# Expert tiles of 32 rows in four column groups, gate and up in one product, and another order of the tile's steps

## Chip, cores and metric

One core of one Trainium2 chip runs the whole program. The metric is device time in microseconds (us); lower is better. Engines: PE is TensorE (PEld its weight loads, PEldq and PEq its sequencer), DVE is VectorE, ACT is ScalarE, POOL is GpSimd, SP is SyncE, which issues most DMAs.

## What is computed

One layer of a diffusion backbone for 128 context tokens and 256 latent tokens, D = 1024, all in f32: modulation, attention and Fourier mixing, and then a hierarchical mixture of experts. The change touches the last part:

```python
g_top_p, g_top_i = lax.top_k(g_prob, 1)                 # best of 4 groups
e_top_l, e_top_i = lax.top_k(e_sel, TOP_K_EXPERTS)      # best 2 of its 4 experts
combine = jnp.sum(jax.nn.one_hot(expert_idx, N_EXPERTS) * e_w[..., None], axis=1)
a = jnp.einsum('nd,edf->nef', t, w_gate)                # 16 experts, 1024 x 512 each
u = jnp.einsum('nd,edf->nef', t, w_up)
act = jax.nn.silu(a) * u * combine[..., None]
y = jnp.einsum('nef,efd->nd', act, w_down)              # 512 x 1024 each
```

384 tokens choose two experts each, 768 rows in all. With the reference's inputs the 16 experts get 33, 12, 5, 22, 35, 52, 87, 36, 81, 46, 42, 27, 55, 37, 114 and 84 rows.

## The kernel before

The program is written engine by engine, each with its own order and semaphores. The first half (modulation, projections, attention, output projection, router logits) ends near 395 us. DVE then ranks the tokens and gives each chosen (token, expert) pair a slot; an expert's slots begin at a multiple of SLOTS = 64, so the experts make 1 tile each but for experts 6, 8, 14 and 15, which make 2: 20 tiles. A table `tab` in SBUF holds each expert's number of tiles, its first tile, and two more sums; every engine reads it at run time (`routed`, L378 to L381) and branches on it. POOL scatters the rows of h2 to a DRAM buffer `slots` (L616), SP loads them tile by tile to `xg` (L522), results go back to `slots` (L555), and at the end POOL gathers each token's two results (L622).

A tile of 64 rows goes through these steps:

- `rows_T` (L927 to L933): PE transposes the rows, four transposes of 128 x 128; ACT copies them to `xeT` (L1515).
- gate, then up (L947): for each of 8 slices of D and each of 2 column groups of PE a product of 64 rows by 256 columns; group g does half of the 512 columns. Gate lands in bank 0, up in bank 4.
- ACT takes exp(-gate) (L1519) as soon as gate is there, while up runs; DVE adds 1, takes the reciprocal and multiplies by gate and by up (L1316 to L1323).
- `between()`: the transposes of the next tile's rows, ahead of the wait for the activations.
- two transposes of the activations (L953), ACT copies them (L1522), and down runs (L961): four slices by 2 groups, 64 rows by 512 columns.
- DVE copies the result to `ye` (L1327), SP stores it with two DMAs (L555).

PE's `expert()` reads three numbers of the table (L380, L381, L967), does the first tile, branches on a second (L990) and on more (L992), and has a loop for those. It stands three times in a loop over 15 experts (L998), once for each set of weight buffers, and a fourth time behind it for expert 15. Weights come in three pieces of 2 MB (gate, up, down) for each expert, in three sets of buffers; SP refills a set when the expert that used it is done, in `expert()` of the SP block: it waits for the last up (`t_u`), loads the rows, gate and up of the expert three further on, waits for and stores the results, and loads the next down.

Of the kernel before, what the change touches and what calls it, by code (L numbers as in the profile page):

```python
# [54 lines left out]
C_RC, C_RS, C_DESC, C_STEP, C_EARLIER, C_IOTA = 1792, 1824, 1856, 1860, 1866, 2122  # L55
NCON = 2186


def constants():
# [6 lines left out]
    t[:, C_STEP:C_STEP + 6] = np.array([-1] + [SLOTS * k for k in range(1, MAX_TILES)])[None, :]  # L66
# [18 lines left out]
    t[:, C_IOTA:C_IOTA + SLOTS] = np.arange(SLOTS)[None, :]  # L85
# [110 lines left out]
def program(nc, a):  # L196
    ctx = ExitStack()
    with ctx:
# [18 lines left out]
        tri, steps6 = con[:, C_TRI:C_TRI + P], con[:, C_STEP:C_STEP + 6]  # L217
        iota = con[:, C_IOTA:C_IOTA + SLOTS]
# [50 lines left out]
        xg = work[:, 0:3072].rearrange("p (s j n) -> p s j n", s=ESLOTS, j=2)  # L269
        xeT = work[:, 3072:3584].rearrange("p (i g s) -> p i g s", i=4, g=2)  # L270
        eg = work[:, 3584:3840]
        tile0 = work[:, 3584:3776].rearrange("p (t n) -> p t n", t=NT)
        actv = work[:, 3840:4096]
        actT = work[:, 4096:4352].rearrange("p (j g s) -> p j g s", j=2, g=2)

        ye = hT[:, :, :].rearrange("p a b -> p (a b)").rearrange("p (s n) -> p s n", n=512)
# [35 lines left out]
        over = rtake(NE * 6, "p (e k) -> p e k", e=NE)  # L312
# [28 lines left out]
        t_g, t_u, t_xeTp, t_xeTs = map(sem, ("t_gate", "t_up", "t_xeT_psum", "t_xeT_sbuf"))  # L341
# [36 lines left out]
        def routed(eng, e):  # L378

            return (eng.value_load(tab[0:1, bass.ds(16 + e, 1)], min_val=0, max_val=ALL_TILES),  # L380
                    eng.value_load(tab[0:1, bass.ds(e, 1)], min_val=1, max_val=MAX_TILES))  # L381

# [3 lines left out]
        def _(sp):  # L386
# [41 lines left out]
            wd = a["w_exp_down"][0].rearrange("e (g p j) n -> p e g (j n)", g=2, p=P)  # L428
# [7 lines left out]
            def load_down(e, s):  # L436
                sp.dma_start(piece(3 * s + 2).rearrange("p (g m) -> p g m", g=2), wd[:, e]).then_inc(d_dn[s], 16)
# [27 lines left out]
            cuts = [parts * q // 4 for q in range(5)]  # L465
            for q, done in enumerate(d_y0 + [d_ymore]):
                sp.dma_start(slots[cuts[q] * P:cuts[q + 1] * P, :].rearrange("(c p) n -> p c n", p=P),
                             yTt[:, 0:D].unsqueeze(1).to_broadcast([P, cuts[q + 1] - cuts[q], D])).then_inc(done, 16)
# [44 lines left out]
            load_gate(2, 2)  # L513

            def rows(t):
                t = nc.s_assert_within(t, 0, ALL_TILES - 1, skip_runtime_bounds_check_because=
                                       "16 experts' counts, 768 in all, are at most 28 tiles")
                return sp.snap(t * SLOTS)

            def load_tile(row, s, j, done):  # L520

                sp.dma_start(xg[:, s, j, :], slots[bass.ds(row, SLOTS), :].rearrange("s (g n) -> (s g) n", g=2)).then_inc(done, 16)  # L522

            def count_only(s, dst):

                sp.dma_start(dst[0:1, :], a["const_table"][0:1, 0:512]).then_inc(d_xg[s], 16)

            def second(first, tiles, s, spare):
                with sp.If(tiles > 1):
                    load_tile(rows(first + 1), s, 1, d_xg[s])  # L530
                with sp.If(tiles < 2):
                    count_only(s, spare)

            def load_rows(row, first, tiles, s):

                load_tile(row, s, 0, d_xg[s])
                second(first, tiles, s, xg[:, s, 1, :])
# [3 lines left out]
            load_up(2, 2)  # L541

            second(*routed(sp, 0), 0, yTt[:, 512:1024])
            first, tiles = routed(sp, 1)
            load_rows(rows(first), first, tiles, 1)
            load_down(2, 2)
            first, tiles = routed(sp, 2)
            load_rows(rows(first), first, tiles, 2)
            count_only(0, yTt[:, 0:512])

            def store(T2, row, buf, done):

                sp.wait_ge(t_ye, T2)
                for g in range(2):
                    sp.dma_start(slots[bass.ds(row, SLOTS), g * 512:(g + 1) * 512], ye[SLOTS * g:SLOTS * (g + 1), buf, :]).then_inc(done, 16)  # L555

            def results(e, s, first, tiles):
                store(sp.snap(first + 2), rows(first), s, d_y0[s])
                with sp.If(tiles > 1):
                    store(sp.snap(first + 3), rows(first + 1), ESLOTS, d_ymore)  # L560
                    with sp.If(tiles > 2):
                        with sp.Fori(2, tiles) as j:
                            row = rows(first + j)
                            load_tile(row, s, 1, d_xmore)
                            store(sp.snap(first + j + 2), row, ESLOTS, d_ymore)

            def expert(e, s):
                first, tiles = routed(sp, e)
                next_first, next_tiles = routed(sp, e + ESLOTS)
                next_row, last = rows(next_first), sp.snap(first + tiles)  # L570

                def refill():

                    load_rows(next_row, next_first, next_tiles, s)
                    load_gate(e + ESLOTS, s)
                    load_up(e + ESLOTS, s)

                with sp.If(tiles < 3):
                    sp.wait_ge(t_u, last)
                    refill()  # L580
# [1002 lines left out]
```

## Time and profile before

| | us |
|---|---|
| median of 3 runs | 713.4 (712.14 to 714.58) |
| the profiled execution | 714.72, span 712.8 |
| PE busy | 606.8 |
| DVE, ACT, POOL busy | 263.9, 109.3, 14.4 |
| first gate of the experts | 414.0 |
| all results stored | 690.1 |

A row of a group of instructions names line, engine, operation, what is written from what, shapes and count, then the busy time, the mean length of one in ns, and the engine's idle time ahead of it with what ended it. "Issue" means that nothing in the profile explains the idle time. In a line's own listing the three numbers are the shortest, median and longest in ns.

### The profile page before, as it was taken

To read this page: it belongs to the slowest core of one execution; us is meant where nothing else is said; L and a number is where in the kernel's file an instruction comes from. 1 tells how busy PE (TensorE), PEld (TensorE's weight loads), DVE (VectorE), ACT (ScalarE), POOL (GpSimd) and SP (SyncE) were. 2 spreads that over 40 slices of the span, in tenths; PEclk is the share of its full clock that TensorE was granted. 3 is DMA by queue.
4 is the path that set the end of the run, shared out by engine and by line. 5 is a ranking of instruction groups with operands and counts; after the bars stand their busy time and mean duration, and the time that the engine had idled before them with its cause. 6 is when DMAs were issued, how large, how long until landed. Compare 5 with 4: busy or idle time off the path is not lost.

```text
span 712.8 us, 9073 instructions
## 1 busy us (share of the span) xinstructions
PE 606.8 (85%) x3069; PEld 334.4 (47%) x3070; DVE 263.9 (37%) x574; ACT 109.3 (15%) x286; POOL 14.4 (2%) x20
## 2 busy tenths in 40 slices
PE   2699998889999999999998477777899999999940
PEld 2145554444555555555445244444464545455510
DVE  2110124685575555523183512222132322323226
ACT  3011123233222222100023010000001010101001
POOL 1000000000000000000000200000000000000011
PEclk9889999999999999999998798999899999999985
DMA  8998177002716251910947689999988999999225
GB/s 321 406 368 317 47 250 311 0 7 112 287 67 254 102 227 41 400 41 20 325 191 305 268 330 389 394 390 424 416 337 320 427 335 427 424 420 423 76 64 221
DMA packets 36460, 186.84 MB, mean 262 GB/s; under 512 B 5746, under 2 KB 6286, under 8 KB 25027
## 3 DMA queue, kind: packets, MB, share of 16 engines
q1 hardware_dynamic: 34690, 180.00, 64.0%
q0 software_dynamic: 1728, 6.29, 2.4%
q8 instruction: 26, 0.43, 0.2%
q14 instruction: 16, 0.12, 0.0%
HBM read 168.27 MB, written 18.01 MB: 261 GB/s over the span
## 4 chain that ended last, share of the span: by engine, by line
PE 45%; issue 40%; DVE 6%; DMA 4%; ACT 2%; DVEq 1%; POOL 1%; SPq 1%; POOLq 0%; ACTq 0%
PE bank L812 11%; PE bank L881 6%; DMA big<-in_w_mod 3%; PE bank L675 3%; PE bank L677 3%; PE bank L866 3%; PE bank L868 3%; PE bank L645 3%; PE bank L784 2%; PE bank L834 2%; PE bank L676 2%; PE bank L709 1%; PE bank L758 1%; PE bank L822 1%; DVEq L1009 1%
## 5 line engine op out<-in xcount | busy, mean ns | idle before, releaser
L947 PE MATMUL bank<-big,work 128*64 128x256 f32 x1280 | 152.0, 399 | 21.2 <-issue 21.2
L947 PEld LDWEIGHTS bank<-big,work 128*64 128x64 f32 x1280 | 101.9, 144 | 76.7 <-issue 39.5
L812 PE MATMUL bank<-hT,big 128*128 128x384 f32 x256 | 87.0, 488 | 1.7 <-ACT big L1448 1.7
L961 PE MATMUL bank<-big,work 128*64 128x512 f32 x320 | 73.1, 598 | 12.8 <-ACT work L1522 12.8
L812 PEld LDWEIGHTS bank<-hT,big 128*128 128x128 f32 x256 | 47.8, 190 | 36.1 <-ACT big L1448 3.6
L1327 DVE COPY hT<-bank 128x512 f32<-128x512 f32 x20 | 13.8, 692 | 98.3 <-PE bank L961 98.3
L961 PEld LDWEIGHTS bank<-big,work 128*64 128x64 f32 x320 | 22.2, 137 | 50.8 <-issue 38.5
L881 PE MATMUL bank<-big 128*128 128x512 f32 x96 | 41.4, 592 | 0.0
L1160 DVE RECIPROCAL big<-big 128x384 f32<-128x384 f32 x16 | 40.8, 2553 | 1.2
L1316 DVE TENSOR_SCALAR work<-work 128x256 f32<-128x256 f32 x20 | 5.9, 295 | 94.6 <-ACT work L1519 94.6
L1318 DVE RECIPROCAL work<-work 128x256 f32<-128x256 f32 x20 | 35.1, 1753 | 1.7 <-issue 0.4
L1519 ACT ACTIVATE work<-bank 128x256 f32<-128x256 f32 x20 | 7.7, 384 | 173.2 <-PE bank L947 173.2
L881 PEld LDWEIGHTS bank<-big 128*128 128x128 f32 x96 | 18.3, 190 | 22.7 <-issue 22.2
L645 PE MATMUL bank<-big 128*32 128x512 f32 x192 | 24.8, 645 | 4.6 <-DMA big<-in_w_mod 4.6
L675 PE MATMUL bank<-big,hT 128*128 128x512 f32 x48 | 26.3, 632 | 2.1 <-DVE hT L1054 2.1
L1137 DVE TENSOR_REDUCE small<-bank 128x1 f32<-128x384 f32 (+1 forms) x24 | 11.2, 466 | 39.4 <-PE bank L784 39.2
L677 PE MATMUL bank<-big,hT 128*128 128x512 f32 x48 | 25.4, 612 | 0.0
L1515 ACT ACTIVATE work<-bank 128x512 f32<-128x512 f32 x20 | 11.9, 597 | 70.5 <-PE bank L932 70.5
L866 PE MATMUL bank<-big 128*128 128x384 f32 x64 | 22.1, 488 | 0.7 <-DVE big L1164 0.7
L1463 ACT ACTIVATE big<-bank,small 128x384 f32<-128x384 f32 (+1 forms) x24 | 12.2, 509 | 47.6 <-DVE small L1139 47.6
L1063 DVE TENSOR_SCALAR small<-small 128x2 f32<-128x2 f32 x3 | 0.5, 170 | 50.7 <-ACT small L1368 50.7
L784 PE MATMUL bank<-big 96*128 96x384 f32 (+1 forms) x48 | 18.2, 463 | 1.2 <-ACT big L1426 1.2
(199 smaller groups left out, 585.0 us busy)
## 6 DMA issues: line engine op xcount, KB each, us to landing
big<-in_w_exp_gate SPq DMA_DIRECT2D x16, 2048.0 KB, 12.3
big<-in_w_exp_up SPq DMA_DIRECT2D x16, 2048.0 KB, 15.5
big<-in_w_exp_down SPq DMA_DIRECT2D x16, 2048.0 KB, 16.0
big<-in_w_mod SPq DMA_DIRECT2D x12, 2048.0 KB, 12.0
big<-in_w_in SPq DMA_DIRECT2D x4, 2048.0 KB, 15.9
slots<-yTt SPq DMA_DIRECT2D x3, 2048.0 KB, 20.8
slots<-hT SPq DMA_DIRECT2D x40, 128.0 KB, 12.0
work<-slots SPq DMA_DIRECT2D x19, 256.0 KB
```

The lines of the kernel that those rows point to most:

```text
L645: i = mm(bank[32 * g:32 * g + 32, :], (c32_late if j else c32)[:, k, :], rpiece((f"mod{j}", q), 2048)[:, k % 2, 512 * g:512 * g + 512], st ...
L675: mm(B[b][:, :], lhs, w[:, 0:512], start=(k == 0), stop=(k == KC - 1))
L677: i = mm(B[7 if t == 0 else b + 2][:, :], lhs, w[:, 800:1312], start=(k == 0), stop=(k == KC - 1))
L784: mm(B[1 + u % 2][:, 0:kn], qT[0:QKH, h, t * P:(t + 1) * P], kT[0:QKH, h, k0:k0 + kn], start=True, stop=True).then_inc(*PE.mark(f"S {u}"))
L812: i = mm(bank[:, 0:NTOK], w[:, k, c0:c0 + P], hT[:, k, :], start=(k == 0), stop=(k == KC - 1))
L866: mm(B[1 + c % 2][:, 0:NTOK], wa[:, k, c * P:(c + 1) * P], oT[:, k, :], start=(k == 0), stop=(k == 3))
L868: i = mm(B[3 + c % 2][:, 0:NTOK], (wf_a[:, k, :] if k < 3 else wf_b)[:, c * P:(c + 1) * P], yT[:, k, :], start=(k == 0), stop=(k == 3))
L881: i = mm(B[OB[t][half]][:, :], uT[:, k, t * P:(t + 1) * P], w, start=(k == 0), stop=(k == KC - 1))
L947: i = mm(B[4 * w][SLOTS * g:SLOTS * (g + 1), 0:256], xeT[:, k % 4, k // 4, :], wgu[:, w, k, g * 256:(g + 1) * 256], start=(k == 0), stop=( ...
L961: i = mm(B[1][SLOTS * g:SLOTS * (g + 1), :], actT[:, f % 2, f // 2, :], wdn[:, f, g * 512:(g + 1) * 512], start=(f == 0), stop=(f == 3))
L1160: nc.vector.reciprocal(gates[:, c, :], gates[:, c, :])
L1318: nc.vector.reciprocal(eg, eg)
```

## The change

- SLOTS is 32: the same routing makes 33 tiles (2, 1, 1, 1, 2, 2, 3, 2, 3, 2, 2, 1, 2, 2, 4 and 3). PE works with four column groups, CG = 4. A group takes 128 columns of gate and the same 128 of up as one product of 256 columns (L941 of the new file), so a tile has 32 products, in bank 0 alone. Exp and DVE's chain work on 128 columns instead of 256, behind the whole product. Down has 16 products of 256 columns (L953), rows need two transposes and activations one (L928, L960).
- The order on PE: gate and up of tile T+1, transposed rows of T+2, down of T, transpose of the activations of T+1. It goes across experts, so `expert()` begins with the second tile of its expert and ends with the first one of the next, for which it reads one more number (L1008).
- `expert()` has the code for second, third and fourth tile one behind the other, then the loop for more, then the next expert's first tile.
- Rows are loaded in pairs of tiles; the PE gather at the start makes two tiles of expert 0 instead of one.
- Results are stored by ACT (four DMAs of 32 x 256) instead of SP (two of 64 x 512). SP refills gate and up behind `t_gu` of the last tile, and down behind `t_y`.
- Up and down of expert 2 are loaded behind the step "logT 2", ahead of the scatter. Zeroing `slots` takes seven DMAs and 5.5 MB instead of four and 7.5 MB.

The core of the diff:

```diff
-SLOTS = 64
+SLOTS = 32
+CG = P // SLOTS
+PAIRS = 2
@@ PE
-                for w in range(2):
-                    for k in range(KC):
-                        for g in range(2):
-                            i = mm(B[4 * w][SLOTS * g:SLOTS * (g + 1), 0:256], xeT[:, k % 4, k // 4, :], wgu[:, w, k, g * 256:(g + 1) * 256],
-                                   start=(k == 0), stop=(k == KC - 1))
-                    i.then_inc(t_u if w else t_g, 1)
-                between()
+                for k in range(KC):
+                    for g in range(CG):
+                        i = mm(B[0][SLOTS * g:SLOTS * (g + 1), 0:256], xeT[:, k % 2, k // 2, :], wgu[:, :, k, g * P:(g + 1) * P],
+                               start=(k == 0), stop=(k == KC - 1))
+                i.then_inc(t_gu, 1)
...
+                def tile(m, next_rows):
+
+                    gate_up(pe.snap(first + (m + 1)), s, gu)
+                    next_rows()
+                    down(pe.snap(first + m), s, dn)
+                    act_T(pe.snap(first + (m + 1)))
...
                 with pe.If(tiles > 1):
-                    tile(pe.snap(first + 2), s, (n_gu, n_dn), after_second)
+                    tile(1, lambda: rows_after(2))
                     with pe.If(tiles > 2):
...
+                        tile(2, lambda: rows_after(3))
+                        with pe.If(tiles > 3):
+                            tile(3, rows_after_pairs)
+                            with pe.If(tiles > 4):
+                                with pe.Fori(4, tiles) as j:
+                                    rows_T(s, 3, (d_xmore, pe.snap((more + j) * 16 - 48)))
+                                    tile(j, lambda: None)
+                                next_expert()
...
+                tiles1 = pe.value_load(tab[0:1, bass.ds(e + 1, 1)], min_val=1, max_val=MAX_TILES)
+                T1 = pe.snap(first + tiles + 1)
+                gate_up(T1, s1, times(n1, 32))
+                with pe.If(tiles1 > 1):
+                    rows_T(s1, 1, (d_xg[s1], times(n1, 32)))
+                with pe.If(tiles1 < 2):
+                    rows_T(s2, 0, (d_xg[s2], times(n2, 32)))
+                down(pe.snap(first + tiles), s, dn)
+                act_T(T1)
@@ ACT
+            def store(t, buf, done):
+
+                act.wait_ge(t_ye, act.snap(t + 2))
+                row = tile_row(act, t)
+                for g in range(CG):
+                    act.dma_start(slots[bass.ds(row, SLOTS), g * 256:(g + 1) * 256], ye[SLOTS * g:SLOTS * (g + 1), buf, :]).then_inc(done, 16)
```

How this moves instructions. On PE, before, at the change from one expert to the next (the jump L990 leads to the reads): the down's matmuls stand ahead of the branch and the reads.

```order
307 L981 UNCONDITIONAL_BRANCH
308 L953 MATMUL bank<-con,work 128x128 x2
309 L961 MATMUL bank<-big,work 64x512 x8
310 L990 COMPARE_AND_BRANCH
...
331 L380 TENSOR_LOAD tab
332 L380 ISA x2
333 L381 ISA
334 L381 TENSOR_LOAD tab
335 L381 ISA x2
336 L967 ISA
337 L967 TENSOR_LOAD tab
338 L967 ISA x2
```

The same place on PE in the changed kernel (L953 is down, L960 the transpose of the activations, L382, L383 and L968 the three reads, L994 the branch on a second tile):

```order
327 L949 REGISTER_ALU
328 L953 MATMUL bank<-big,work 32x256 x16
329 L960 MATMUL bank<-con,work 128x128
330 L382 ISA
331 L382 TENSOR_LOAD tab
332 L382 ISA x2
333 L383 TENSOR_LOAD tab
334 L383 ISA x2
335 L968 ISA
336 L968 TENSOR_LOAD tab
337 L968 ISA x2
338 L994 COMPARE_AND_BRANCH
```

The reads stood behind eight down products and now stand behind one transpose. In the whole program PE has 403 rows before and 521 now; its loop over experts is rows 250 to 373 before and rows 259 to 467 now.

On ACT, before, two tiles of an expert are exp, row copy and activation copy with nothing between them but a branch:

```order
216 L1519 ACTIVATE work<-bank 128x256
217 L1514 REGISTER_ALU
218 L1515 ACTIVATE work<-bank 128x512
219 L1522 ACTIVATE work<-bank 128x256
220 L1540 COMPARE_AND_BRANCH
221 L1519 ACTIVATE work<-bank 128x256
```

and now four stores stand between the activation copy of a tile (L1568) and the next exp (L1563):

```order
297 L1563 ACTIVATE work<-bank 128x128
298 L1557 REGISTER_ALU
299 L1558 ACTIVATE work<-bank 128x256
300 L1568 ACTIVATE work<-bank 128x128
301 L1575 ISA
302 L1575 DMA slots<-hT 32x256
303 L1575 ISA
304 L1575 DMA slots<-hT 32x256
305 L1575 ISA
306 L1575 DMA slots<-hT 32x256
307 L1575 ISA
308 L1575 DMA slots<-hT 32x256
```

The stores came from SP's queue to ACT's and are those of the tile before.

## Rows read from the trace of the kernel before

**Rows 1.** The page, part 1: busy us, share of the span, instructions.

```profile
PE 606.8 (85%) x3069; PEld 334.4 (47%) x3070; DVE 263.9 (37%) x574; ACT 109.3 (15%) x286; POOL 14.4 (2%) x20
```

**Rows 2.** Busy time by stretch; behind POOL the granted clock, DMA share, GB/s.

```profile
430.00:520.00 90.00, 70.83 (x468) 40.62 (x470) 17.91 (x25) 6.58 (x16) 0.00 (x0) 0.89 1.01 406
520.00:590.00 70.00, 66.09 (x492) 37.20 (x490) 21.46 (x30) 7.23 (x18) 0.00 (x0) 1.00 0.90 354
...
660.00:690.40 30.40, 24.60 (x178) 12.53 (x174) 8.03 (x12) 2.02 (x5) 0.00 (x0) 1.00 0.18 48
```

**Rows 3.** Groups of instructions by line and shape.

```profile
L947 PE MATMUL bank<-big,work 128*64 128x256 f32 x1280 | 152.0, 399 | 21.2 <-issue 21.2
...
L932 PE MATMUL bank<-con,work 128*128 128x128 f32 x80 | 13.1, 287 | 1.1 <-ACT work L1504 0.7 <-DMA work<-in_const_table 0.4
```

**Rows 4.** Timeline of a warm tile: start us, us, engine, line, [idle before].

```profile
597.69 3.65 PE L961 MATMUL bank<-big,work 128*64 128x512 f32 x16 [0.60 <-ACT work L1522]
...
600.89 6.90 PEld L947 LDWEIGHTS bank<-big,work 128*64 128x64 f32 x64 [0.43 <-issue]
...
604.85 0.38 ACT L1519 ACTIVATE work<-bank 128x256 f32<-128x256 f32 x1 [7.21 <-PE bank L947]
605.26 0.29 DVE L1316 TENSOR_SCALAR work<-work 128x256 f32<-128x256 f32 x1 [3.11 <-ACT work L1519]
605.63 1.75 DVE L1318 RECIPROCAL work<-work 128x256 f32<-128x256 f32 x1
607.46 0.42 DVE L1320 TENSOR_TENSOR work<-work,bank 128x256 f32<-128x256 f32 x1
...
609.80 3.65 PE L961 MATMUL bank<-big,work 128*64 128x512 f32 x16 [0.58 <-ACT work L1522]
```

**Rows 5.** Timeline, the first downs and gates.

```profile
414.00 8.81 PE L947 MATMUL bank<-big,work 128*64 128x256 f32 x64 [3.91 <-issue]
...
425.02 0.23 PEld L961 LDWEIGHTS bank<-big,work 128*64 128x64 f32 x4 [1.14 <-issue]
...
433.14 9.71 PE L947 MATMUL bank<-big,work 128*64 128x256 f32 x64 [4.44 <-issue]
...
465.72 7.13 PE L947 MATMUL bank<-big,work 128*64 128x256 f32 x64
```

**Rows 6.** PE's branches L990, in 420 to 500 and in 500 to 690 us.

```profile
L990 PEldq COMPARE_BRANCH  x5: 345/5055/6105, 425.1 to 493.5; - x5
...
L990 PEldq COMPARE_BRANCH  x11: 65/213/330, 512.6 to 670.6; - x11
```

**Rows 7.** DMA queues (packets, MB, share) in 400 to 460, 460 to 520, 520 to 590.

```profile
q8 instruction: 5, 0.08, 0.5%
...
q8 instruction: 8, 0.13, 1.0%
...
q1 hardware_dynamic: 3397, 24.76, 90.0%
```

**Rows 8.** Timeline, the modulation product in four column groups.

```profile
171.25 3.64 PE L645 MATMUL bank<-big 128*32 128x512 f32 x32
```

**Rows 9.** PE's loop branch and the end of its third read of the table.

```profile
L998 PEldq COMPARE_BRANCH  x5: 67/209/427, 462.7 to 658.9; - x5
...
L967 PEldq SEQ_ASSERT x16: 18/18/18, 413.7 to 661.2; - x16
```

**Rows 10.** The same operation at another width, from the page, part 5.

```profile
L1160 DVE RECIPROCAL big<-big 128x384 f32<-128x384 f32 x16 | 40.8, 2553 | 1.2
```

**Rows 11.** Timeline, the end of the last tile.

```profile
686.30 0.69 DVE L1327 COPY hT<-bank 128x512 f32<-128x512 f32 x1 [4.74 <-PE bank L961]
687.18 1.14 SPq L555 DMA_DIRECT2D slots<-hT  x2
690.13 0.17 DVE L1349 COPY small<-small 128x3 f32<-128x3 f32 x1 [3.13 <-DMA slots<-hT]
```

**Rows 12.** The stores' times from issue to landing, 640 to 692 us.

```profile
DMA to landing us min/median/max: 2.2/2.3/20.2
```

More of the change, by code:

```diff
@@ L381, in routed, with tile_row @@
                     eng.value_load(tab[0:1, bass.ds(e, 1)], min_val=1, max_val=MAX_TILES))
+        def tile_row(eng, t):
+            t = nc.s_assert_within(t, 0, ALL_TILES - 1, skip_runtime_bounds_check_because=
+                                   "16 experts' counts, 768 in all, are at most 40 tiles")
+            return eng.snap(t * SLOTS)
         block = ctx.enter_context(nc.Block())
@@ L513, in _ @@
             load_gate(2, 2)
[L515 to L522, printed above, removed]
+            sp.wait_ge(*PE.at("logT 2"))
@@ L545, in _ @@
[L545 to L548, printed above, removed]
-            count_only(0, yTt[:, 0:512])
-            def store(T2, row, buf, done):
-                sp.wait_ge(t_ye, T2)
-                for g in range(2):
[L555 to L565, printed above, removed]
+            load_rows(*routed(sp, 1), 1)
@@ L569, in expert @@
                 next_first, next_tiles = routed(sp, e + ESLOTS)
[L570 to L580, printed above, removed]
-                results(e, s, first, tiles)
-                with sp.If(tiles > 2):
-                    refill()
+                long_expert(s, first, tiles)
+                sp.wait_ge(t_gu, sp.snap(first + tiles))
+                load_rows(next_first, next_tiles, s)
+                load_gate(e + ESLOTS, s)
+                load_up(e + ESLOTS, s)
+                sp.wait_ge(t_y, sp.snap(first + tiles))
                 load_down(e + ESLOTS, s)
@@ L998, in _ @@
+                down(pe.snap(first + tiles), s, dn)
+                act_T(T1)
+            tiles0 = pe.value_load(tab[0:1, 0:1], min_val=1, max_val=MAX_TILES)
+            gate_up(1, 0, 32)
+            with pe.If(tiles0 > 1):
+                rows_T(0, 1, (rows0, 1))
+            with pe.If(tiles0 < 2):
+                rows_T(1, 0, (d_xg[1], 32))
+            act_T(1)
             with pe.Fori(0, NE // ESLOTS) as g:
@@ L1524, in expert @@
-            def expert(e, s, n, last=False):
-                first, tiles = routed(act, e)
-                def after_first():
-                    if last:
-                        with act.If(tiles > 1):
-                            rows_T(act.snap(first + 2))
-                    else:
-                        rows_T(act.snap(first + 2))
-                def after_second():
-                    if not last:
-                        with act.If(tiles < 3):
-                            rows_T(act.snap(first + 3))
-                tile(act.snap(first + 1), after_first)
+                av(xeT, B[2][:, 0:256].rearrange("p (i g s) -> p i g s" if gathered else "p (i s g) -> p i g s", i=2, g=CG), ACT.Copy).then_inc(t_xeTs, 1)
@@ L1540, in expert, with tile @@
+            def expert(e, s, last=False):
+                first, tiles = routed(act, e)
+                def tile(T1):
+                    gate_exp(T1)
+                    rows_T(act.snap(T1 + 1))
+                    act_T(T1)
                 with act.If(tiles > 1):
[L1541 removed]
+                    tile(act.snap(first + 2))
+                    store(first, s, d_y0[s])
                     with act.If(tiles > 2):
                         with act.Fori(2, tiles) as j:
[L1544 to L1547 removed]
@@ L1549, in _ @@
-            rows_T(1, gathered=True)
+                            tile(act.snap(first + j + 1))
+                            store(first + j - 1, ESLOTS, d_ymore)
+                if not last:
+                    tile(act.snap(first + tiles + 1))
+                with act.If(tiles < 2):
+                    store(first, s, d_y0[s])
+                with act.If(tiles > 1):
+                    store(first + tiles - 1, ESLOTS, d_ymore)
+            rows_T(1, gathered=True)
+            gate_exp(1)
@@ L1555, in _ @@
+            expert(NE - 1, (NE - 1) % ESLOTS, last=True)
             for t in range(NT):
```

226 lines of the change are left out of this document (125 added, 101 removed).

## Prediction

> **What bounds the kernel now.** I read the totals first [rows 1], then the stretches [rows 2]. The reader should see two halves. Up to 400 us PE is busy nearly throughout, and the change hardly touches that part. From 414 to 690 us run the experts: 20 tiles of 64 rows. From 430 to 520 us the DMA engines are full (share 1.01) and PE waits (70.8 of 90 us); from 520 us PE is the bound: 66.1 of 70 us busy in 520 to 590, clock 1.00, while the DMA share falls to 0.90. The last weights land near 660 us (share 0.18 after that), and PE still works to 686 us. So both resources are close: an expert has 6.3 MB of weights and 0.5 MB of rows and results, 16.7 us at the 406 GB/s of full queues, and a tile takes 12.1 us of PE (597.69 to 609.80 us, the starts of two downs, [rows 4]). The stage ends with the last down, a copy, a store, and the gather at 690.1 us [rows 11]; 22.7 us of tail follow, which stay.
>
> Then I looked at what lies between two tiles. Gate and up run 6.9 us, exp starts 4.0 us after their first load and the chain exp, add, reciprocal, two products ends about when PE is done; down runs 3.65 us, and right behind it stands the next tile's first load, 0.43 us late [rows 4]. In that down PE's sequencer does the next expert's branch and three reads of the table of counts: from the branch's start at 658.9 to past 661.2 us, 2.3 us, and with L990, the register steps and the semaphore 2.7 to 3.2 us (the upper end is 600.89 minus 597.69) [rows 4, 9]. They cost nothing now because 16 queued matmuls hide them.
>
> **The rate of the matmuls.** One f32 product stands in the trace as two matmuls and two loads, a transpose as one of each (L947: 1280 for 20 tiles of 32 products; L932: 80 for 20 tiles of 4) [rows 3]. In two column groups 64 matmuls of 256 columns take 6.9 us, 107 ns each. In four groups the trace has 512 columns only: 32 in 3.64 us, also 107 ns each [rows 3, 8], which is four at a time. So 256 columns in four groups should come every 53 ns: gate and up of a tile 3.4 us for 6.9, down 1.7 for 3.65. No row shows a load and its matmul more often than every 107 ns, so the other end is 6.9 and 3.4 us. I take 53, since L645 shows the four groups truly side by side.
>
> **The new path of a tile.** The routing makes 33 tiles of 32 rows. From the first load of gate and up to the release of the transpose of the activations: exp starts after 4.0 us (64 at 53 ns is as long as the 32 at 107 ahead of exp today), then exp 0.28 (between half of today's 0.38 and all of it), add 0.26 (of 0.29), reciprocal 0.96 (1.75 at 256, 2.55 at 384: 6.2 ns a column), two products 0.28 each (of 0.42), gaps of 0.03 to 0.08 between them as now: **6.3 us** [rows 4, 10]. Beside it PE has 3.4, two transposes and a down of 1.7, 5.4 us in all: hidden, about 1 us of PE idle. So the chain, not PE's work, sets a tile.
>
> **What the new order uncovers.** The transpose of the activations is now the last thing queued on PE ahead of the control code: in the order's rows it is followed by the reads of the next expert and only then by gate and up. In the trace control code behind a waiting instruction doesn't start before that wait ends: the first branch L990 stands behind a down that waited until 425.02 us, and starts at 425.1 us, while that down's matmuls have yet to run [rows 5, 6]. So the 2.7 to 3.2 us of each expert's head are paid in full, now with nothing queued: 16 x 2.9 = 46 us. One more read (tiles of the next expert) with its semaphore stands ahead of 15 first tiles: 15 x 0.9 = 14. Branches ahead of 17 other tiles: 17 x 0.3 = 5. With 32 steps from tile to tile: 32 x 6.3 + 46 + 14 + 5 = **267 us**, 8.3 us a step.
>
> The start: the first gate comes at 414.0 us after three reads [rows 5]; now one read stands there: 411, and 1.7 for the cold start that it has today too. The end, from the last gate's first load: 6.3, transpose 0.3, copy 0.4, down 1.9 (1.7 and its latency), copy 0.5, four store issues at 0.58 (two take 1.14) 2.3, landing 2.2 to 2.3 [rows 11, 12]: 14 us. Together 411 + 1.7 + 267 + 14 = 693.7, against 690.1: 3.6 us late already.
>
> **The loop's code.** By the order's rows, with four instructions for a product and two for a transpose, PE's loop over three experts grows from 1,687 to 3,166 instructions (five copies of gate and up for each expert instead of three; a short expert skips most of them). What the trace shows of code: in the first pass over the loop 5 packets come on the instruction queue, in the second 8, of 16 KB each, and from 520 to 660 us none [rows 7]; of the first five branches L990 that skip code, four take about 5 us (median 5.06, longest 6.1), the eleven later ones 0.2 [rows 6]. So skipped code must be fetched, behind full DMA queues; the 8 packets of pass two are the whole body, and then it stays. Code of pass one was fetched again in pass two, so what is kept can't be much more than this body. I take it that a body of 15 packets does not stay. Then every expert but the one of four tiles (whose jump is short) pays a jump over two or more packets: 14 x 5.1 = 71 us. Today such a stall hides partly in the down (4.4 us of idle PE behind the first one, with the reads, [rows 5]); in the new order it can't. The bounds: 14 x 2.2 (a small transfer with idle queues, [rows 12]) = 31 us, and with the four jumps back to the loop's start missing too, 18 x 6.1 = 110. Neither end needs a DMA limit: a step of 11 us per tile is 22 us an expert, over the 16.7 of the weights, so nothing overlaps with waits for weights.
>
> On this the Trainium skill, page "Runtime: NRT & Kernel Launch", section "Instruction fetch mechanics", says that PE's instruction memory holds 128 KiB, 2048 instructions, refilled in blocks of 16 KiB, and that a taken branch to a block outside of it waits for a fetch. By that rule 1,687 fit and 3,166 don't, which is the same result; the trace agrees on the size of a packet and on the loop that stays. If all code stayed, the sum would be that of case 1 below.
>
> **The clock.** After idle stretches of 3.9 and 4.4 us PE ran 64 matmuls in 8.8 and 9.7 us instead of 7.1, granted clock 0.89 on average there, so partly at 1.2 GHz [rows 2, 5]. With a stall each expert boundary is idle 8 us: 15 x 1.7 = 25 us, at most 15 x 2.6 = 39.
>
> **Sum.** 3.6 + 71 + 25 = 100 us on the profiled run's 714.7; the median is 1.3 us below it. Forecast **813 us**.
>
> **What costs nothing.** The loads of up and down of expert 2 move ahead of the scatter into idle DMA time; nobody waits for them, and would not lose above 1 us each if that gap were full. The smaller zeroing (5.5 for 7.5 MB near 94 us) lies beside busy PE. The stores leave SP, whose refills no longer wait for results; DMA had 7 idle us of 70 for that [rows 2], worth nothing once PE is late. On ACT four issues a tile take 2.3 us behind the wait for the copied result; the next exp is queued behind them. They start about 0.7 us after the transpose and exp is wanted 4.4 us after it: hidden with 1.3 us to spare. If an issue on full queues takes longer, the next exp waits: 10 us in all if every third tile lost 1 us. The second gathered tile is free: as many columns as before, at four groups.
>
> **Rivals.** (1) The code stays, or fetches hide: 717 + 0 to 25 for the clock, 717 to 741, about 728. For it: the cache's size is not in any row; against: the second pass fetched again. (2) Faster: the reads run ahead of the waiting transpose and the code stays. Place: between transpose and next gate; a step is then 6.4 us and the weights bind. Last weights at 660 minus 7 idle; expert 14's up four transfers earlier, 22 us with their rows, at 631; then seven tiles: 631 + 1.7 + 6 x 6.4 + 14 = 685, 5 us early, **708 us**. It decides at a step of (690.1 - 411 - 1.7 - 14) / 32 = 8.2 us: below it the change wins, and my 8.3 without any stall is just above. Against it: the branch behind the down's wait. (3) A pair can't go below 107 ns: gate 3.4 longer and down 1.3 past the chain, 33 x 4.7 = 155 us over case 1: 870 or more. It would mean that four groups of 32 rows give no gain for 256 columns.
>
> **Chances.** Stalls as forecast (748 with the short fetches and a warm clock, 866 with all upper bounds) 0.66; case 1, 0.17; case 2, 0.10; case 3, 0.05; some balance at the old time, 0.02. The range takes the first two and leaves out the ends: 716 to 858. Within 0.3% (2 us, about what this measurement can tell from none) lies little of case 1 and 2: 0.04; faster 0.12; slower 0.84.
>
> **What would show it.** L941 in 3.4 us at full clock (else case 3). Chain of 6.3 from its first load to L960. Idle PE of 3 us ahead of L941 at each expert, 8 with a stall; branches L994 to L998 with 5 us in all passes; more than 50 packets on the instruction queue (26 now); DMA share below 0.8 after 520 us. If the instruction queue is silent after the second pass, the stall step is wrong; if L941 follows L960 within 0.5 us, the control step is.

## The result, and the profile after

The kernel after takes 873.2 us (871.2 to 877.5), the one before 713.2: ratio **1.225** (95% interval 1.220 to 1.230). The forecast was 813 with a range of 716 to 858, so the direction held and the size didn't: 100 us were forecast, 160 came. Its profiled run has a span of 871.3 us. The kernel before has two states, near 700 and near 712 us; its four runs and its trace here lie at the slower one, most of those that the experiments' ratios go by at the faster one, so 1.225 and those ratios differ in their base by up to some 2 percentage points.

The page of the kernel after, parts 1 and 2 (busy tenths in 40 slices of 21.8 us) and the instruction queue of part 3:

```profile
PE 617.7 (71%) x4654; PEld 330.6 (38%) x4655; DVE 263.9 (30%) x639; ACT 115.1 (13%) x326; POOL 14.5 (2%) x20
...
PE   3699989899999999965644356466763643568860
...
PEclk9799999999999999996876578688787676688985
DMA  8983720270733806579499686546554679532006
...
q8 instruction: 75, 1.23, 0.5%
```

Against [rows 1] PE is busy 11 us more in a span 158 us longer. The front half is as it was; from slice 19 (about 410 us) on PE is busy 3 to 8 tenths, its clock is down, and the DMA queues are no longer full. The instruction queue moved 75 packets (26 in before).

The same by stretch (busy us of PE, PEld, DVE, ACT, POOL; then granted clock, DMA share, GB/s), to be laid beside [rows 2]:

```profile
410.00:520.00 110.00, 51.83 (x633) 26.19 (x628) 14.79 (x34) 6.58 (x21) 0.00 (x0) 0.73 0.78 302
520.00:590.00 70.00, 43.13 (x531) 22.07 (x527) 10.81 (x25) 4.70 (x15) 0.00 (x0) 0.75 0.58 219
590.00:660.00 70.00, 42.48 (x562) 22.09 (x554) 12.98 (x30) 5.64 (x18) 0.00 (x0) 0.81 0.63 231
```

In 520 to 590 us PE falls from 66.1 busy us to 43.1 and the DMA share from 0.90 to 0.58: neither bounds the kernel any more. The groups of gate and up, of down, and of the transpose of the activations (busy us, mean ns, idle before them), which answer to [rows 3]:

```profile
L941 PE MATMUL bank<-big,work 128*32 128x256 f32 x2112 | 171.2, 494 | 169.7 <-issue 168.7 <-ACT work L1558 0.9
L953 PE MATMUL bank<-big,work 128*32 128x256 f32 x1056 | 65.1, 388 | 3.3 <-issue 3.3
...
L960 PE MATMUL bank<-con,work 128*128 128x128 f32 x33 | 10.8, 329 | 7.5 <-DVE work L1349 7.5
```

PE stood idle 168.7 us ahead of gate and up for "issue", that is, for its own sequencer; the same row of before had 21.2. What the sequencer did there are branches, in ns (min, median, max); L994, L996 and L998 are the questions whether an expert has more than 1, 2 or 3 tiles, L1025 is the jump back of the loop over three experts:

```profile
L994 PEldq COMPARE_BRANCH  x16: 67/77/7682, 416.0 to 823.7; - x16
...
L996 PEldq COMPARE_BRANCH  x12: 68/4150/6759, 423.7 to 831.7; - x12
...
L998 PEldq COMPARE_BRANCH  x4: 68/4768/6559, 579.1 to 838.1; - x4
...
L1025 PEldq COMPARE_BRANCH  x5: 67/4975/5229, 473.4 to 821.5; - x5
```

Taken one by one, 19 of these 37 branches last 3.3 to 7.7 us, together 107.2 us: 15 jumps ahead, one at every expert's end but that of the expert of four tiles (87.1 us), and the four jumps back (20.1). The others last 0.07 to 0.4 us. In before the jumps had such a price four times [rows 6] and the jump back never [rows 9].

A second wait follows each jump back, and no branch shows it. Behind the jump at 552.6 us PE's sequencer reads the table (L382) at 557.7 and goes on only at 562.1:

```profile
L382 PEldq TENSOR_LOAD <-tab x1: 307/307/307, 557.7 to 557.7; - x1
L382 PEldq FUSED_REGOPS  x1: 157/157/157, 562.1 to 562.1; - x1
```

In each of the four passes one packet comes on the instruction queue in this gap, and the gaps last 4.0 to 4.9 us, together 17.6. The run small, below, has no such gap. So waits for code take 107.2 + 17.6 = 125 us.

Two places of PE's timeline, one behind the three reads at an expert's head, ahead of its second tile and without a stall, one inside an expert of four tiles, for [rows 4]:

```profile
501.19 0.33 PE L960 MATMUL bank<-con,work 128*128 128x128 f32 x1 [0.19 <-DVE work L1349]
503.78 5.35 PE L941 MATMUL bank<-big,work 128*32 128x256 f32 x64 [2.27 <-issue]
...
801.52 3.66 PE L941 MATMUL bank<-big,work 128*32 128x256 f32 x64
805.11 0.44 PE L928 MATMUL bank<-con,work 128*128 128x128 f32 x2
805.48 1.93 PE L953 MATMUL bank<-big,work 128*32 128x256 f32 x32
807.58 0.33 PE L960 MATMUL bank<-con,work 128*128 128x128 f32 x1 [0.17 <-DVE work L1349]
807.91 3.66 PE L941 MATMUL bank<-big,work 128*32 128x256 f32 x64
```

Warm, the new tile is what it was meant to be: 64 matmuls in 3.66 us, a step of 6.39 us (807.91 - 801.52). After 2.27 us of idle PE the same 64 take 5.35 us: partly at 1.2 GHz instead of 2.4 (granted clock 0.68 in 503.80 to 509.10 us). Of the 33 gates 7 take 3.66 us and 26 take 4.9 to 6.4.

### The profile page after: what moved, and what is told of

It is laid out like the page before. It is cut to its first block, busy times and chain, and to the rows that moved or that the text cites. A ratio compares the mean times of both kernels' runs of the same rounds, so it can differ in the third digit from the quotient of the medians.

```text
span 871.3 us, 12996 instructions
## 1 busy us (share of the span) xinstructions
PE 617.7 (71%) x4654; PEld 330.6 (38%) x4655; DVE 263.9 (30%) x639; ACT 115.1 (13%) x326; POOL 14.5 (2%) x20
## 4 chain that ended last, share of the span: by engine, by line
issue 52%; PE 36%; DVE 5%; DMA 3%; ACT 1%; DVEq 1%; POOL 1%; SPq 1%; POOLq 0%; ACTq 0%
PE bank L806 9%; PE bank L875 5%; DMA big<-in_w_mod 3%; PE bank L669 3%; PE bank L671 2%; PE bank L860 2%; PE bank L862 2%; PE bank L639 2%; PE bank L778 2%; PE bank L828 2%; PE bank L670 1%; PE bank L703 1%; PE bank L752 1%; PE bank L816 1%; DVEq L1036 1%
## 5 line engine op out<-in xcount | busy, mean ns | idle before, releaser
L941 PE MATMUL bank<-big,work 128*32 128x256 f32 x2112 | 171.2, 494 | 169.7 <-issue 168.7
L941 PEld LDWEIGHTS bank<-big,work 128*32 128x32 f32 x2112 | 91.2, 141 | 240.2 <-issue 223.1
L1343 DVE TENSOR_SCALAR work<-work 128x128 f32<-128x128 f32 x33 | 7.5, 228 | 341.3 <-ACT work L1563 341.3
L953 PE MATMUL bank<-big,work 128*32 128x256 f32 x1056 | 65.1, 388 | 3.3 <-issue 3.3
L1563 ACT ACTIVATE work<-bank 128x128 f32<-128x128 f32 x33 | 9.2, 278 | 332.5 <-PE bank L941 332.5
L953 PEld LDWEIGHTS bank<-big,work 128*32 128x32 f32 x1056 | 31.9, 111 | 25.9 <-issue 9.4
L1345 DVE RECIPROCAL work<-work 128x128 f32<-128x128 f32 x33 | 31.4, 953 | 2.4
L1355 DVE COPY hT<-bank 128x256 f32<-128x256 f32 x33 | 14.0, 424 | 17.6 <-issue 10.1
L1568 ACT ACTIVATE work<-bank 128x128 f32<-128x128 f32 x33 | 9.2, 278 | 64.4 <-PE bank L960 64.4
L828 PE MATMUL bank<-big,work 128*64 128x128 f32 x112 | 17.2, 283 | 0.0
```

The costliest lines, as they stand in the source:

```text
L828: i = mm(o, vv[:, s, h * VH:(h + 1) * VH], pT[:, u % 2, n * P:(n + 1) * P], start=(n == 0), stop=(n == len(slots) - 1))
L941: i = mm(B[0][SLOTS * g:SLOTS * (g + 1), 0:256], xeT[:, k % 2, k // 2, :], wgu[:, :, k, g * P:(g + 1) * P], start=(k == 0), stop=(k == KC ...
L953: i = mm(B[1][SLOTS * g:SLOTS * (g + 1), 0:256], actT[:, f, :], wdn[:, f, g * 256:(g + 1) * 256], start=(f == 0), stop=(f == CG - 1))
L1345: nc.vector.reciprocal(eg, eg)
```

## Experiments

**Theory**: the loop's code, almost twice as long, no longer stays on the chip, so jumps wait for fetches in every pass; idle PE loses its clock; and the reads of the table have lost their cover. **Rivals**: the new order or the reads alone make the waits; or the price is that of the narrow tiles and of the stores on ACT's queue. On the chips of the experiments the kernel before took 701 to 709 us (medians), with single runs from 696 to 717, so kernels are compared by their ratio to it.

### small: the same work, a shorter loop

```diff
                 with pe.If(tiles > 1):
-                    tile(1, lambda: rows_after(2))
-                    with pe.If(tiles > 2):
-                        tile(2, lambda: rows_after(3))
-                        with pe.If(tiles > 3):
-                            tile(3, rows_after_pairs)
...
+                    with pe.Fori(1, tiles) as j:
+                        gate_up(pe.snap(first + j + 1), s, gu)
...
+                        down(pe.snap(first + j), s, dn)
+                        act_T(pe.snap(first + j + 1))
```

> The kernel after, with one copy of gate, up and down for all further tiles of an expert (a loop over them) instead of four: by the order's rows, counted as before, PE's loop over three experts is about 1,430 instructions for 3,166. Order of work, tiles, DMAs and arithmetic stay. Theory (the code of the loop doesn't stay on the chip, and each jump over a part of it waits for a fetch): the branches with 3 to 8 us go after the first pass, 107 us of them in the trace of after less some 20 in the first pass; the gates behind them are less cold, but idle 2.3 us at each expert's head still costs a cold start: 710 to 770 us, likeliest 755; at most 40 packets on the instruction queue (75 in after). Rival (the stall is a price of the branch itself, or of fetches behind the weights, however long the loop is): 850 or more, branches as before. Second rival (the tiles of 32 rows or the stores on ACT's queue cost the time, the fetches are beside it): over 800 with short branches.

Two DMAs of 1 KB are new with it, which keep a semaphore's count right.

Measured: 732.2 us, ratio **1.042** (1.031 to 1.052), 743 us on the scale of 713.2. The same two rows of its page:

```profile
q8 instruction: 18, 0.29, 0.2%
...
L943 PE MATMUL bank<-big,work 128*32 128x256 f32 x2112 | 151.8, 450 | 55.2 <-issue 54.2
```

No branch after 407 us lasts a microsecond; the longest of the 16 that ask for a further tile is 0.43 us. Of the 22.5% the long code makes some 18 points, 130 us: 114.5 us less idle ahead of gate and up (168.7 to 54.2) and 19.4 us less busy time of the same 2112 matmuls, which are less often cold. The rival that narrow tiles or stores cost the time falls: both are still there, and only 4.2% is left.

### both: the reads covered again

On top of small, the transpose of the activations goes behind the control code:

```diff
                         left = pe.snap(tiles - j)
+                        T1 = pe.snap(first + j + 1)
+                        act_T(pe.snap(first + j))
+                        gate_up(T1, s, gu)
...
                         down(pe.snap(first + j), s, dn)
-                        act_T(pe.snap(first + j + 1))
...
                 tiles1 = pe.value_load(tab[0:1, bass.ds(e + 1, 1)], min_val=1, max_val=MAX_TILES)
+                act_T(T0)
                 gate_up(T1, s1, gu1)
```

> As the run before (one copy for the further tiles), and the transpose of the activations moved behind the control code: each expert's reads of the table, its register steps and branches now come ahead of the wait for the activations and behind the queued down. Theory: with neither fetches nor uncovered reads a step from tile to tile is the chain's 6.4 us, and the weights bind: 700 to 725 us, likeliest 708 (the prediction's rival 2), gates warm, 3.66 us each. Rival (the reads were hidden anyway, or something else than PE's control fills the gap between tiles): the same time as the run before. Were the step above 8.2 us, it would be slower than the kernel before.

Measured: 705.6 us, ratio **1.0067** (1.0024 to 1.0111). Busy time in one stretch, and gate and up's row on the page:

```profile
520.00:590.00 70.00, 59.74 (x923) 31.02 (x911) 20.96 (x48) 8.33 (x28) 0.00 (x0) 0.95 1.02 418
```

```profile
L943 PE MATMUL bank<-big,work 128*32 128x256 f32 x2112 | 132.7, 406 | 15.6 <-DMA big<-in_w_exp_up 12.4
```

The place of the wait has moved: gate and up now wait for weights (12.4 us) and 2.2 us for the sequencer, the transpose ahead of them waits 13.4 us for it, and the queues are full (1.02). The order cost 3.5 points, 25 us; 0.7 points are left for everything else. The forecast's 708 us for this case would be a ratio of 0.993, so that rival was 1.4 points too hopeful.

### reads: the new order of control with the long loop

The edit of both in the kernel after, without the shorter loop.

> The kernel after with its long loop, and only the move of the transpose of the activations behind the control code (the second edit of the run called both). Theory (stalls of the code and uncovered reads add up, and both can hide only as far as the chain of exp, reciprocal and products reaches): a head with a stall is 8 to 10 us of control; of it 2 to 2.5 us now lie beside the queued down and the chain, 19 stalls stay: 15 to 45 us less than after, ratio to before 1.16 to 1.20. Rival (the order was the cause, the long loop only matters where nothing covers it): under 1.08.

Measured: ratio **1.159** (1.145 to 1.173), at the lower edge of what was expected. The instruction queue still has 75 packets. Alone the move is worth 6.7 points, more than on the short loop (3.5); I take it that part of each stall now lies beside down and the chain too, which no run separates. The order alone leaves 15.9%, the short loop alone 4.2%: the rival that the order alone was the cause falls.

### warm: work for the clock

```diff
                 act_T(T1)
+                for i in range(5):
+                    mm(B[5][:, 0:256], ident, con[:, 0:256], start=True, stop=True)
```

> The run called small, with five products of 128x128 by 256 columns of constants queued behind the transpose of the activations at each expert's end: some 2 us of PE work that nobody reads, beside the reads of the table. Theory (after 2.3 us of idle PE the next gate and up run partly at 1.2 GHz, 5.35 us instead of 3.66): gates after a head come back to 3.7 to 4 us, the line's busy time falls from 151.8 to about 128 us, and the whole is 12 to 20 us faster than small: ratio to before 1.015 to 1.025. Rival (the gate is long for another reason, such as weights or rows that come late, or the reads slow the sequencer): busy time as in small and a ratio of 1.04 or more.

Measured: ratio **1.027** (1.016 to 1.037), against 1.042 of small. The ratio's interval overlaps with that of small, so the effect is read from gate and up's row on the page and from the timeline. First a gate behind a head in small, then the row and one place of warm:

```profile
535.21 5.35 PE L943 MATMUL bank<-big,work 128*32 128x256 f32 x64 [2.25 <-issue]
```

```profile
L943 PE MATMUL bank<-big,work 128*32 128x256 f32 x2112 | 126.7, 390 | 28.6 <-issue 27.9
```

```profile
565.93 0.33 PE L962 MATMUL bank<-con,work 128*128 128x128 f32 x1 [0.18 <-DVE work L1359]
566.10 2.32 PE L1025 MATMUL bank<-con 128*128 128x256 f32 x10
569.30 3.66 PE L943 MATMUL bank<-big,work 128*32 128x256 f32 x64 [0.88 <-issue]
```

Products that nobody reads take 25.1 us off the products that count (151.8 to 126.7; 33 warm ones are 33 x 3.66 = 120.8). So a head without any stall, 2.3 us, was mostly enough for a cold start; it isn't a fixed limit, as in small one gate behind 2.26 us of idle took 3.66 us and one behind 0.85 us took 5.34.

### pad_all and pad_one: a longer loop in the kernel before

```diff
+                if s in (0,):                      # pad_all: (0, 1, 2)
+                    with pe.If(tiles > MAX_TILES - 1):
+                        for i in range(40):        # pad_all: 80
+                            mm(B[1][0:SLOTS, 0:128], tile0[:, 0, :], h2[:, 0, 0:128], start=True, stop=True)
                 tile(pe.snap(first + 1), s, (n_gu, n_dn), after_first)
```

> The kernel before, with 80 products (320 instructions) behind a branch that is never taken into, at the head of each of the three experts in PE's loop: 2,653 instructions for 1,687, and nothing else. Nothing of it runs. Theory (length of the loop decides): jumps and the jump back wait for fetches in all passes, 15 to 25 of 5 to 6 us, of which some 2 us each hide behind the down; gates cold after them: 770 to 830 us, over 50 packets on the instruction queue (26 in before). Rival (length doesn't matter, the reads or the new order or the narrow tiles make the stalls): 713 to 720 us.

> The kernel before, with 40 such products (160 instructions) at the head of one of the three experts only: 1,849 instructions in the loop. Theory (what is kept is about 2,048 instructions, from the loop of 1,687 that stays and that of 3,166 that doesn't): 713 to 718 us, no stalls after the first pass. If less is kept than 1,849, or if jumping over code costs by itself: 730 or more.

Measured: pad_all 845.4 us, ratio **1.201** (1.187 to 1.215): code that never runs makes the old kernel, with its 64-row tiles and old order, nearly as slow as the kernel after. It is slower than the 770 to 830 us expected: 26 branches take 2.3 to 7.9 us, where I had expected 15 to 25. And pad_one 799.7 us, ratio **1.140** (1.129 to 1.152), where I had expected none: 1,849 instructions don't stay. Two rows of its page, and the loop's jump back (ns, min, median, max):

```profile
q8 instruction: 57, 0.93, 0.5%
...
L947 PE MATMUL bank<-big,work 128*64 128x256 f32 x1280 | 170.1, 432 | 86.3 <-issue 86.3
```

```profile
L1002 PEldq COMPARE_BRANCH  x5: 67/7289/7377, 467.3 to 742.4; - x5
```

The four taken jumps back now take over 7 us each, where [rows 9] has at most 0.43, and gate and up wait 65 us more than in [rows 3]. Either less is kept than 1,849 instructions, or the count alone doesn't decide.

### shift, pad_ten and shift63: number or place

I counted PE's instructions from the start of its program and cut them into blocks of 256, taken for the 16 KB of one packet. The loop of before starts at about 3,086 and ends at 4,773: blocks 12 to 18, seven. With pad_one it reaches 4,935: eight. So the pad went ahead of the loop (shift: 40 products; shift63: 63), or was made small (pad_ten: 10 products inside):

```diff
+            tiles0 = pe.value_load(tab[0:1, 0:1], min_val=1, max_val=MAX_TILES)
+            with pe.If(tiles0 > MAX_TILES - 1):
+                for i in range(40):                # shift63: 63
+                    mm(B[1][0:SLOTS, 0:128], tile0[:, 0, :], h2[:, 0, 0:128], start=True, stop=True)
             with pe.Fori(0, NE // ESLOTS) as g:
```

> The kernel before with its loop as it is (1,687 instructions) and 40 products (160 instructions) that never run, behind one branch ahead of the loop, so that the loop starts 165 instructions later. By blocks of 256 instructions (the packets of 16 KB) counted from the program's start, the loop spans 7 blocks in before, 8 in the slow run with 1,849, and 8 here. Theory (7 blocks stay and 8 don't, wherever the loop begins): stalls in all passes, ratio 1.08 to 1.15, over 45 packets on the instruction queue. Rival (the number of instructions counts, not where they lie): ratio 1.00 to 1.01, about 26 packets.

> The kernel before with only 10 products (42 instructions) that never run, at the head of the first of the three experts: 1,729 instructions, 7 blocks if before has 7. Both theories: no stalls after the first pass, ratio 1.00 to 1.01, and then it isn't a branch over code at the head that made the run with 1,849 slow; a third view (a jump ahead at the head of an expert costs by itself): 1.05 or more.

> As the run called shift, with 63 products (252 instructions) instead of 40 ahead of the loop, so that with the branch and the read the loop starts about 258 instructions, one block of 16 KB, later than in before and lies in the blocks as there. Theory (the number of blocks that the loop spans decides): no stalls after the second pass, ratio 1.00 to 1.01 (the read costs 1 us), at most 30 packets on the instruction queue. Rival (anything ahead of the loop, the branch over it, or the later address costs): ratio 1.08 or more as in shift.

Measured:

| | loop | starts at | blocks | packets | ratio |
|---|---|---|---|---|---|
| before | 1,687 | 3,086 | 7 | 26 | 1 |
| pad_ten | 1,729 | 3,086 | 7 | 20 | 1.001 (0.996 to 1.005) |
| pad_one | 1,849 | 3,086 | 8 | 57 | 1.140 (1.129 to 1.152) |
| shift | 1,687 | 3,251 | 8 | 54 | 1.140 (1.122 to 1.158) |
| shift63 | 1,687 | 3,344 | 7 | 20 | 1.000 (0.996 to 1.004) |

The jump back in shift and, below it, in shift63:

```profile
L1002 PEldq COMPARE_BRANCH  x5: 67/6798/7703, 470.0 to 740.7; - x5
```

```profile
L1002 PEldq COMPARE_BRANCH  x5: 67/208/229, 462.5 to 646.1; - x5
```

The same loop, moved by 165 instructions, costs 14%; moved by a whole block it costs nothing. Whether it stays hangs on how many blocks it touches: seven stay, eight don't. The trace bears out the block: shift63 fetches seven packets in 400 to 470 us and none in 470 to 640. The rule doesn't hang on the exact start either: with blocks of 256, any start of before's loop up to 63 instructions behind an edge gives the same column of sevens and eights (3,086 is 14 behind one). And "eight stay, nine don't" is ruled out, since 1,687 instructions can't touch nine blocks, wherever they begin, and shift doesn't stay.

Two things stay open. Why eight don't stay: a smaller store, or one of eight whose last place a block fetched ahead takes, would both do it. And before fetched eight packets again in its second pass [rows 7], with two more long branches than shift63 (four and two); the two padded kernels that stay did not (20 packets for 26), and their profiled runs took 700.8 and 701.8 us against its 714.7.

### lean, early, early2: is there a version that beats both?

lean takes first and count of the second and third expert from values at hand:

```diff
-                first, tiles = routed(pe, e)
-                more = pe.value_load(tab[0:1, bass.ds(33 + e, 1)], min_val=0, max_val=ALL_TILES)
+                first, tiles = known if s else routed(pe, e)
```

> The run called both, with fewer reads of the table on PE: the second and third expert of a pass take their first tile and their count from values at hand (first plus tiles, and the count read for the expert before), the count of further tiles is read only where a fourth tile needs it, and the first gate stands ahead of its one read. Theory: the 15.6 us that PE idles in both behind its own control (13.4 ahead of the transpose, 2.2 ahead of gate and up) fall to some 5, and the start is 1.4 us earlier; the weights take part of that back where the queues are full (share 1.02 in 520 to 590 us): 3 to 9 us less than both, ratio to before 0.995 to 1.003. Rival (weights bind everywhere, so PE's control is covered): ratio 1.005 to 1.009 as both.

Measured: ratio **1.0076** (1.0041 to 1.0111), the same as both. PE's waits for its own sequencer (columns: waiting line, releaser, us, times, longest) fell from 15.6 to 8.3 us, and the waits for weights and activations took their place:

```profile
PE bank L962 <- DVE work L1364: 19.4, 30, 3.6
PE bank L943 <- DMA big<-in_w_exp_up: 16.5, 5, 4.9
...
PE bank L962 <- issue: 5.5, 2, 3.8
...
PE bank L943 <- issue: 2.8, 2, 2.3
```

The rival held: the weights' stream binds. So the next two start it earlier, early ahead of the third expert's rows, early2 behind them:

```diff
+            sp.wait_ge(t_gu, sp.value_load(tab[0:1, 0:1], min_val=1, max_val=MAX_TILES))   # early
+            load_gate(ESLOTS, 0)
+            load_up(ESLOTS, 0)
             load_rows(*routed(sp, 2), 2)
                                                    # early2: the three lines stand here
```

> The run called lean, with the weights of the fourth expert (gate and up, into the first buffer) requested as soon as the first expert's gates are done, ahead of the third expert's rows and SP's reads for the loop; in all experts the rows are requested behind gate and up instead of ahead. In lean that first refill was issued at 428.96 us, while the first expert's gates ended near 424.1, and the DMA share was 0.52 and 0.28 in 410 to 420 and 420 to 430 us. Theory (the stream of weights that is full from there on sets the end, so its start counts): the refill some 4.5 us earlier, the whole 2 to 5 us faster, ratio to before 1.000 to 1.005. Rival (the end is set by PE's steps and their chain, 6.3 us a tile, not by the stream): ratio 1.006 to 1.010 as lean.

> As the run called early, but with the rows ahead of the weights everywhere, as in lean: only the first refill of gate and up is requested sooner, behind the third expert's rows and ahead of SP's reads for the loop. In early the stream began at 421 us, 8 us sooner than in lean, but PE then waited 33.4 us for rows and counts that stood behind 4 MB of weights (none such in lean but 5.1 us). Theory (both the stream's start and PE's wait for rows count): refill at 422 to 424 us, waits for rows back to 5 to 10 us, whole 2 to 5 us faster than lean: ratio to before 1.000 to 1.005. Rival (PE's chain of 6.3 us a tile sets the end): 1.006 to 1.010 as lean.

Measured: early **1.012** (1.007 to 1.016), not faster. It issued the refill at 421.0 us, 8 us sooner than lean, and paid with rows that stood behind the weights:

```profile
PE bank L939 <- DMA work<-in_const_table: 24.0, 5, 8.9
...
PE bank L939 <- DMA work<-slots: 9.4, 2, 4.8
```

early2 **1.0011** (0.9985 to 1.0038), inside what was expected: the refill came 17.8 us after the first gate's start instead of 21.4 in lean, the waits for rows were 5.7 us again, and the kernel is level with the one before, within what can be measured. No version that I ran beats it.

## Why the prediction missed

By its own steps, in the profiled runs: the gather can start at 848.6 us (690.1 in before, [rows 11]), 158.5 us later, though the first gate starts 6.5 us earlier (407.5 for 414.0). So the whole loss lies between the first gate and the last store.

- **The start** was better than forecast: 407.5 us at full clock for 411 and a cold start of 1.7, 5 us.
- **The rate** held: 3.66 us for a forecast of 3.4. Case 3, the pair at 107 ns, did not come; that its number, 870 or more, is near the measured 873 is chance.
- **The tile's path** held: a warm step is 6.39 us for 6.3 and the transpose's 0.3.
- **The uncovered control: right in kind, too large by a quarter.** Of the 168.7 us of idle ahead of gates 99.4 lie in long branches (the rest of their 107.2 lies beside queued matmuls or ahead of the last down) and 17.6 in the gaps behind the jumps back. 51.7 us are left, for a forecast of 46 + 14 + 5 = 65; small, without stalls, has 54.2. A head of three reads without a stall leaves PE idle for 2.15 to 2.4 us, not 2.9. The run both bears out that order was the reason.
- **The loop's code: right in kind, too small in size.** "14 jumps x 5.1 = 71 us" was 19 x 5.6 = 107 us, and 17.6 us in the gaps behind the jumps back. Three parts of the term failed. I had put the four jumps back into the upper bound alone, though a loop of which nothing stays must miss there too: 20 us. The wait behind each of them stood in no bound. And I took the median of before's stalls, 5.06 us, for the jumps; they took 5.8 (87.1 over 15, one more than the 14 counted). The bound of 110 us was too low for the 125 in all.
- **The clock: too small by half.** "15 x 1.7 = 25 us, at most 39" was 171.2 - 120.8 = 50.4 us. I had the idle stretches of 3.9 and 4.4 us of [rows 5] and took only boundaries with a stall to be cold. But after 2.27 us of idle a gate takes 5.35 us too, so heads without a stall are cold as well: 26 gates are, each 1.9 us longer on average, where I had 15 and 1.7. The run small, without a stall, still has 31 us of it, and warm has 6.
- **The sum** with what was measured: the 3.6 us of the forecast, less 5 for the start and 13 for the control, and 99.4 + 17.6 + 3.3 (the last expert's jump) = 120 of code and 50 of clock, 156 against 158.5 in the trace. Code and clock account for the miss; it would have been larger, had the start and the control not come out lower.
- **The rule of what stays**: the forecast needed only that 1,687 stays and 3,166 doesn't, and for that it held. My later reading, in pad_one's expectation, that about 2,048 instructions stay was wrong: the same 1,687 fail when they touch an eighth block. The Trainium skill, page "Runtime: NRT & Kernel Launch", section "Instruction fetch mechanics", gives PE 2048 instructions in blocks of 256, which would be eight blocks; the runs agree with the blocks, and the loop of eight of them did not stay (1.140 in shift). There the measurement decides. The prediction told that section's rule for branches loosely: in the Trainium skill's words a branch waits when its target "isn't in the current 2-page window". The jump back over the seven blocks of before, 0.43 us at most, shows that more than two stay.
- **The rivals**: case 1 (code stays) was forecast at 717 to 741; small, where it does, is 743 on that scale, just past its end. Case 2 was forecast at 708; both is 718. I put that down to the weights, which bind from 430 us on and whose stream starts late: early2, with an earlier start, came down to 1.0011.
- **The range** was cut where it mattered: 866 us with all upper bounds stood in the text and was left outside, as two terms at their ends seemed unlikely together. The measured 873 lies past even that, as both terms passed their bounds (125 for 110, 50 for 39). They weren't independent: each stall also makes a cold gate.

## What to carry to other kernels

Before unrolling a body inside a loop with a dynamic count, count PE's instructions over the loop, cut them into blocks of 256 from the program's start, and compare with a loop that is known to stay (here seven blocks); past that each jump, the one back included, cost 3.3 to 7.7 us in the kernel after, and even code ahead of the loop can push it over. Put reads of registers and branches ahead of the wait for an operand and behind queued matmuls, not behind the wait. Where two costs feed each other (a stall and the cold matmuls behind it), take their upper bounds together.

## What I had not expected of the hardware

- The place of a loop in the instruction stream: 160 instructions that never run, ahead of it, made an unchanged loop 14% slower, 252 made it no slower.
- How little idle time costs the clock: behind 2.15 to 2.4 us of idle at a head the next 3.66 us of matmuls mostly became 5.35; five useless products there brought it back to 3.66.
- How little a stall hangs on the load of the queues: in the kernel after, the jump back took 5.2 us in 410 to 520 us (DMA share 0.78) and 4.9 in 520 to 590 us (share 0.58). What made it 7.3 us in the padded loop of before wasn't tried.
